# Gate folded into the second mixer's output weights, and three late norms split around the first products

### What is the reference?

```python
def rms_norm(x, g):
    y = x * lax.rsqrt(jnp.mean(x * x, axis=-1, keepdims=True) + NORM_EPS)
    return y * g

# end of first_block, second mixer:
    yx = (o * jax.nn.silu(z)) @ w_out        # 256x1024 @ 1024x1024
    x = x + g_x * yx                         # g_x: one gate value per column
    return rms_norm(x, final_norm_g)

# second_block, layers i = 0, 1:
    hn = rmsnorm(h, mixer_norm[i])
    q, k, v = qkv_heads(hn, w_qkv[i])
    o = stick_breaking_attention(q, k, v) if i % 2 == 0 else moba_attention(q, k, v, rel_bias)
    h = h + jnp.einsum('bsd,de->bse', o, w_o[i])
    hn = rmsnorm(h, ffn_norm[i])
    h = h + (swiglu(hn, w1[j], w3[j], w2[j]) if i % 2 == 0 else moe_swiglu(hn, ...))
```

### Which lines change?

The four units of the second mixer's output weights are multiplied in place (in `raw`) by the gate on GpSimd before ScalarE rounds them, and VectorE then adds the output blocks to the state with no gate product. The order of the last pairs of that output product changes, so that the first half of the columns ends earlier. GpSimd also forms `w_lo` of the second unit of the first attention's weights. In n2, n3 and n4 TensorE turns chunks 0 to 3 first; chunks 4 and 5 are turned after the first group of products and 6 and 7 after the second (at n3 the first two groups are themselves cut in halves). At n2 alone ScalarE takes the squares of the state between chunks 3 and 4, and VectorE its product by the final gain as well.

```diff
@@ -289,7 +289,7 @@
 
     B_VALUES = {j: [(j // 4, j % 4)] for j in range(8)}
     B_OUT = {8: [(0, 0), (0, 1)], 9: [(1, 0), (1, 1)], 10: [(2, 0), (2, 1)], 11: [(3, 0)], 12: [(3, 1)], 13: [(4, 0)],
-             14: [(5, 0)], 15: [(4, 1)], 16: [(5, 1)], 17: [(6, 0), (6, 1)], 18: [(7, 0), (7, 1)]}
+             14: [(5, 0)], 15: [(4, 1)], 16: [(5, 1)], 17: [(6, 0)], 18: [(7, 0), (6, 1), (7, 1)]}
     B_ROUNDS = 2 * PAIRS
 
     B_HALF_SPLITS = [14, 15]
@@ -747,11 +747,9 @@
 
         def late_x(st, cb):
 
-            if st == "n2":
-                return sem("b_x_done"), TT * (cb + 1)
             if st == "n4":
                 return sem("ff_x_done"), TT * (cb + 1)
-            name = {"n3": "o0"}[st]
+            name = {"n2": "b_out", "n3": "o0"}[st]
             return emptied["dve"], emptied_by(group_at[name] + TT * (cb + 1) - 1)[1]
 
         def group_ends(st):
@@ -909,6 +907,8 @@
                     if m not in whole_units:
                         continue
                     act.wait_ge(*raw_landed(m))
+                    if at["b_out"] <= m < at["qkv0"]:
+                        act.wait_ge(sem("weights_gated"), m - at["b_out"] + 1)
                     if splits_before(m) >= NSPLIT:
                         wait_used(act, whole_units[splits_before(m) - NSPLIT])
                     nc.scalar.activation(w_hi[:, split_slot(m), :], raw_unit(m), ACT.Copy).then_inc(hi_ready, 1)
@@ -973,13 +973,13 @@
                         act.wait_ge(*reached(st, "h_full", c // 2 + 1 if l is not None else c + 1))
                     nc.scalar.activation(h_hi[:, c, 0:tiles * P], work[:, c % 2, 0:tiles * P], ACT.Copy).then_inc(stage_sem["h_hi"], 1)
 
-            def late_norm(st, read_before):
+            def late_norm(st, read_before, chunks=range(CH)):
 
                 if read_before is not None:
                     wait_used(act, read_before)
                 if st == "n2":
                     act.wait_ge(sem("mix_gain_ready"), 1)
-                for c in range(CH):
+                for c in chunks:
                     act.wait_ge(*reached(st, "transposed", c + 1))
                     nc.scalar.activation(h_hi[:, c, 0:TOK], late_turned(c), ACT.Copy, scale=late_gain(st, c)).then_inc(stage_sem["h_hi"], 1)
 
@@ -1195,8 +1195,9 @@
             split(at["qkv0"] + 1)
 
             split(at["qkv0"] + 2)
-            late_norm("n2", None)
+            late_norm("n2", None, range(4))
             row_squares("f1", lambda t: xs[:, t, :], late_x("n2", 1), 0)
+            late_norm("n2", None, range(4, CH))
             row_squares("n2", lambda t: work[:, 2 * t:2 * t + 2, :].rearrange("p a n -> p (a n)"), (sem("f1_gained"), 2), 2)
 
             def evac_v(st):
@@ -1407,9 +1408,9 @@
                 for t in range(tiles):
                     nc.vector.tensor_scalar(diag[:, t, :], eye, r[:, t:t + 1], None, ALU.mult).then_inc(stage_sem["diag"], 1)
 
-            def late_norm(st):
-
-                for c in range(CH):
+            def late_norm(st, chunks=range(CH)):
+
+                for c in chunks:
                     dve.wait_ge(*reached(st, "h_hi", c + 1))
                     nc.vector.scalar_tensor_tensor(h_lo[:, c, 0:TOK], late_turned(c), late_gain(st, c), h_hi[:, c, 0:TOK].bitcast(F32),
                                                    ALU.mult, ALU.subtract).then_inc(stage_sem["h_lo"], 1)
@@ -1775,13 +1776,16 @@
 
             attention_b(gate_bx)
             dve.wait_ge(sem("gate_ready"), 6)
-            residual("b_out", "b", 2, lambda t: 0)
-            late_norm("n2")
+            residual("b_out", "b", 2, None)
+            late_norm("n2", range(4))
+            dve.wait_ge(*late_x("n2", 1))
             dve.wait_ge(sem("final_gain_landed"), 16)
             gained = lambda t: work[:, 2 * t:2 * t + 2, :].rearrange("p a n -> p (a n)")
             for t in range(TT):
                 nc.vector.tensor_tensor(gained(t), xs[:, t, :], gate_b[:, 1, :], ALU.mult).then_inc(sem("f1_gained"), 1)
-            split(at["qkv0"] + 2)
+            late_norm("n2", range(4, CH))
+            dve.wait_ge(lo_ready, splits_before(at["qkv0"] + 2))
+            state["split"] = at["qkv0"] + 2
             r = roots("f1", TT)
             dve.wait_ge(*reached("n2", "squares", TT))
             then(nc.vector.scalar_tensor_tensor(stat[:, 6:8], stat[:, 2:4], 1.0 / D, r, ALU.mult, ALU.mult), "dve_step")
@@ -2080,11 +2084,27 @@
             root("n1", 4)
 
             pool.wait_ge(sem("constants_landed"), 32)
+            def gate_unit(n):
+
+                m = at["b_out"] + n
+                pool.wait_ge(*raw_landed(m))
+                pool.wait_ge(sem("gate_ready"), 6)
+                w = raw_unit(m).rearrange("p (c n) -> p c n", c=4)
+                g = gate_b[:, 0, n % 2 * 512:(n % 2 + 1) * 512].unsqueeze(1).broadcast_to([P, 4, 512])
+                nc.gpsimd.tensor_tensor(w, w, g, ALU.mult).then_inc(sem("weights_gated"), 1)
+
             for h in range(HEADS):
+                if h in (6, 8, 10, 12):
+                    gate_unit((h - 6) // 2)
                 pool.wait_ge(sem(f"near_landed_{h % NEAR_RING}"), 64 * (h // NEAR_RING + 1))
                 b = near_bias(h).rearrange("p t (r c) -> p t r c", c=GRID_W)
                 nc.gpsimd.tensor_tensor(b, b, near.unsqueeze(1).unsqueeze(1).broadcast_to([P, TT, GROWS, GRID_W]), ALU.add)\
                   .then_inc(sem("b_bias_ready"), 1)
+            second = at["qkv0"] + 1
+            pool.wait_ge(lo_ready, splits_before(second))
+            pool.wait_ge(hi_ready, splits_before(second + 1))
+            nc.gpsimd.tensor_tensor(w_lo[:, split_slot(second), :], raw_unit(second), w_hi[:, split_slot(second), :].bitcast(F32),
+                                    ALU.subtract).then_inc(lo_ready, 1)
             root("f1", TT)
             root("n2", TT)
             root("n3", TT)
@@ -2183,9 +2203,9 @@
                                                 start=True, stop=True)
                     last.then_inc(stage_sem["transposed"], 1)
 
-            def late_norm(st):
-
-                for c in range(CH):
+            def late_chunks(st, chunks):
+
+                for c in chunks:
                     if c == 0 or c == (2 if st == "n4" else 4):
                         pe.wait_ge(*late_x(st, min(c, 1)))
                     if c >= 4:
@@ -2208,6 +2228,8 @@
                     for half in range(2):
                         for i in range(4):
                             half_group(name, pos, half, i, ("cols", i, TOK), None, st if pos == 0 and i == 0 else None)
+                            if (pos, half, i) in ((0, 0, 0), (0, 0, 1)):
+                                late_chunks(st, (4 + 2 * i, 5 + 2 * i))
                             if (pos, half, i) == spread_at:
                                 spread_root(st)
 
@@ -2582,11 +2604,11 @@
             attention_b()
 
 
-            late_norm("n2")
+            late_chunks("n2", range(4))
             late_linear("qkv0", "n2", (0, 1, 2))
             pe.wait_ge(sem("future_ready"), 1)
             attention_filled("s")
-            late_norm("n3")
+            late_chunks("n3", range(4))
             g0 = group_at["ff"]
 
             def ff_out(j):
@@ -2613,21 +2635,23 @@
                     who, n = emptied_by(g - 2 if j else g0 - 1)
                     pe.wait_ge(emptied[who], n)
                     hi, lo = unit_view(w_hi, m, 8), unit_view(w_lo, m, 8)
-                    for i in range(2):
+                    for i, c0, c1 in ((0, 0, 4), (1, 0, 4), (0, 4, 8), (1, 4, 8)) if g == g0 else ((0, 0, 8), (1, 0, 8)):
                         b = ff_banks(g)[i]
-                        for c in range(CH):
+                        for c in range(c0, c1):
                             if g == g0 and i == 0:
                                 pe.wait_ge(*reached("n3", "h_lo", c + 1))
                             f = slice(i * P, (i + 1) * P)
                             nc.tensor.matmul(b[:], hi[:, c, f], h_both[:, :, c, 0:TOK], start=c == 0, stop=False)
                             ins = nc.tensor.matmul(b[:, 0:TOK], lo[:, c, f], h_hi[:, c, 0:TOK], start=False, stop=c == CH - 1)
+                        if g == g0 and c0 == 0:
+                            late_chunks("n3", (4 + 2 * i, 5 + 2 * i))
                     ins.then_inc(product, 1)
                     if g == g0:
                         spread_root("n3")
                 if j:
                     ff_out(j - 1)
             ff_out(HF - 1)
-            late_norm("n4")
+            late_chunks("n4", range(4))
             late_linear("qkv1", "n4", (0, 1, 0))
             attention_filled("m")
```

### Where does the old version spend its time?

How to read it: one execution, slowest core, us unless ns; L and a number is a source line. 1 busy time by engine, 2 the same in 40 slices (tenths; PEclk the granted TensorE clock), 3 DMA queues, 4 the chain that set the end, 5 groups by cost and what they waited for, 6 DMA issues and landing times.

```text
span 1794.0 us, 38835 instructions
## 1 busy us (share of the span) xinstructions
PE 1706.6 (95%) x17029; PEld 1071.1 (60%) x17029; DVE 701.4 (39%) x1207; ACT 522.5 (29%) x916; POOL 56.2 (3%) x54
## 2 busy tenths in 40 slices
PE   6999999999989999999999999999999999998876
PEld 3776677896668778888876344434535353442313
DVE  3673864335776766666675111011011111110011
ACT  3435844334565655445453000000000000000001
POOL 0120000010200000000000000000000000000000
PEclk9999999999999999999998999999999999999999
DMA  9453035554424745555559999999999999999995
GB/s 340 141 209 120 2 119 204 142 159 95 83 72 162 192 141 188 188 192 189 180 195 396 425 408 399 423 424 425 423 426 423 425 423 425 425 423 426 423 426 226
DMA packets 152399, 498.13 MB, mean 278 GB/s; under 512 B 27624, under 2 KB 54672, under 8 KB 121520
## 3 DMA queue, kind: packets, MB, share of 16 engines
q1 hardware_dynamic: 150272, 491.85, 71.7%
q0 software_dynamic: 912, 3.31, 0.6%
q10 hardware_dynamic: 1056, 0.57, 0.1%
HBM read 494.62 MB, written 1.07 MB: 276 GB/s over the span
## 4 chain that ended last, share of the span: by engine, by line
issue 48%; PE 40%; DVE 6%; ACT 4%; POOL 1%; DMA 0%; ACTq 0%; POOLq 0%; DVEq 0%
PE bank L2124 8%; PE bank L2126 8%; PE bank L2125 8%; PE bank L2622 3%; PE bank L2319 2%; PE bank L2623 2%; DVE w_lo L1329 1%; ACT w_hi L914 1%; PE bank L2368 1%; PE bank L2354 1%; PE bank L2148 1%; PE bank L2182 1%; PE bank L2251 1%; PE bank L2400 1%; PE bank L2469 1%
## 5 line engine op out<-in xcount | busy, mean ns | idle before, releaser
L1329 DVE TENSOR_TENSOR w_lo<-raw,w_hi 128x2048 fp32r<-128x2048 f32 x97 | 221.0, 2289 | 168.3 <-ACT w_hi L914 168.3
L914 ACT ACTIVATE w_hi<-raw 128x2048 fp32r<-128x2048 f32 x98 | 185.8, 1908 | 128.8 <-PE bank L2126 86.1
L1989 DVE TENSOR_TENSOR act_s<-act_s,bank 128x384 f32<-128x384 f32 (+1 forms) x40 | 22.7, 617 | 419.9 <-PE bank L2736 419.9
L2124 PE MATMUL bank<-h_both,w_hi 128*128 128x256 f32 (+1 forms) x480 | 153.2, 319 | 2.9 <-DVE w_lo L1329 2.8
L2736 PE MATMUL bank<-ring_top,xe 128*32 128x512 f32 (+1 forms) x1440 | 144.7, 546 | 5.9 <-DMA ring_top<-in_e_w 5.4
L2125 PE MATMUL bank<-h_both,w_hi 128*128 128x256 f32 (+1 forms) x480 | 150.3, 313 | 0.0
L2126 PE MATMUL bank<-h_both,w_lo 128*128 128x256 f32 (+1 forms) x480 | 150.2, 313 | 0.0
L2736 PE MATMUL bank<-ring_h,xe 128*32 128x512 f32 (+1 forms) x1280 | 125.8, 540 | 4.7 <-DMA ring_h<-in_e_w 4.7
L1277 ACT ACTIVATE act_s<-bank 128x384 f32<-128x384 f32 (+1 forms) x40 | 19.1, 543 | 367.6 <-PE bank L2736 367.6
L2622 PE MATMUL bank<-h_both,w_hi 128*128 128x512 f32 x352 | 123.3, 394 | 1.0 <-DVE w_lo L1329 1.0
L2124 PE MATMUL bank<-w_hi,h_both 128*128 128x512 f32 x288 | 115.1, 400 | 0.4 <-DVE h_both L1456 0.4
(11 more groups left out here) (352 smaller groups left out, 2482.2 us busy)
## 6 DMA issues: line engine op xcount, KB each, us to landing
ring_w<-in_e_w SPq DMA_DIRECT2D x72, 1024.0 KB, 25.4
ring_top<-in_e_w SPq DMA_DIRECT2D x56, 1024.0 KB, 23.9
ring_h<-in_e_w SPq DMA_DIRECT2D x40, 1024.0 KB, 22.9
raw<-in_w SPq DMA_DIRECT2D x33, 1024.0 KB, 5.2
ring_low<-in_e_w SPq DMA_DIRECT2D x32, 1024.0 KB, 21.8
raw<-in_w_qkv SPq DMA_DIRECT2D x24, 1024.0 KB, 5.1
ring_top<-in_e_w SPq DMA_DIRECT2D x32, 768.0 KB, 24.1
ring_h<-in_e_w SPq DMA_DIRECT2D x32, 768.0 KB, 23.0
```

The lines of the kernel that those rows point to most:

```text
L914: nc.scalar.activation(w_hi[:, split_slot(m), :], raw_unit(m), ACT.Copy).then_inc(hi_ready, 1)
L1329: nc.vector.tensor_tensor(w_lo[:, split_slot(m), :], raw_unit(m), w_hi[:, split_slot(m), :].bitcast(F32), ALU.subtract).then_inc(lo_ready, 1)
L1989: ins = nc.vector.tensor_tensor(act_s[:, t, 0:width], act_s[:, t, 0:width], bank[3 + t][:, 0:width], ALU.mult)
L2124: nc.tensor.matmul(out_, a_hi, b_hi, start=start, stop=False)
```

### How fast was the old version?

| | before |
|---|---|
| time, median of 3 runs | 1797.74 us (1796.43 to 1799.08) |
| the profiled execution's span | 1794.0 us |
| mean granted TensorE clock | 0.993 |
| TensorE busy | 1706.6 us (95%) |
| VectorE busy | 701.4 us (39%) |
| ScalarE busy | 522.5 us (29%) |
| GpSimd busy | 56.2 us (3%) |
| start of the first product after n2 | 526.34 us |
| start of the first product after n3 | 652.17 us |
| start of the first product after n4 | 842.55 us |

### What was expected?

TensorE was taken to bound this part, standing still only between an old hidden state's end and the next norm. Terms -2.9 + 2.6 + 0.4 = +0.1 us gave 1797.8 us, range 1794.2 to 1801.2.

### Did it help?

New time over old: 1.0039, so close to no change.

| | before | after |
|---|---|---|
| time, median | 1797.04 us (6 runs) | 1802.95 us (6 runs) |
| ratio after/before | | 1.0039, 95% interval 1.0029 to 1.0049 |
| span of the profiled execution | 1794.0 us | 1803.5 us |
| GpSimd busy | 56.2 us | 78.4 us |

The kernel is slower: the medians differ by 5.9 us, and the ratio of the table comes to 7.0 us. That is outside the forecast range, on the side to which the forecast gave one chance in ten.

A forecast was written before the change was run, and what follows sets the result against it.

The forecast's parts named there:

- n2: Norm between second mixer and first attention: products start earlier; of some 5 us only about 2.9 reach the end.
- n3: Norm before the dense feed-forward: squares wait for turns put behind the first products; all that follows shifts, 2.6 us lost.
- n4: Norm before the second attention: the same delay of the squares, mostly in slack, about 0.4 us lost.
- five passes over weights in GpSimd's idle time: GpSimd during the second mixer: its five passes over weights lie in idle time and were expected to cost nothing.
- The low clock after that wait: Before the dense feed-forward: the longer wait could bring the low clock there too; named only as a risk.
- its way to slower: GpSimd's 10 us split of the second weight unit cancels the gain, plus low clock before feed-forward: 1802.8 us; slower 0.10.

### Why was the prediction wrong?

**The main cause: GpSimd's passes were not free.** The forecast was that five passes over weights in GpSimd's idle time (four that multiply by the gate, one that forms a `w_lo`) cost nothing. The gate passes, 4.5 to 4.8 us each, hold VectorE: a scaling of probabilities that takes 0.49 us took 2.59 and 3.64 us when it started within a pass, and ended each time 0.28 us after the pass. VectorE's softmax steps are on the path of the second mixer, where TensorE waits for the transposed probabilities, so the mixer took 104.77 us instead of 97.93. TensorE stood still for 5.1 us of that; behind two such waits its granted clock was 0.50 for some 3 us, and its matmuls took 1.7 us longer. With only the gate passes left out, and ScalarE's wait for them, the mixer took 98.21 us, and the whole kernel was 2.0 us above before instead of 5.9. With only the gate part put into the kernel before, it took 104.70 us, and the kernel 5.5 us more than before. That is the failed step: an engine was judged by its idle time, and not by what its instructions keep from another engine. The trace before had the sign of it, a scaling of 1.51 us instead of 0.48 that ended 0.29 us behind a near-bias addition on GpSimd.

The Trainium skill, page "SBUF — State Buffer", section "Who interferes with whom", states that VectorE and GpSimd share one pair of SBUF ports under an exclusive lock that the holder keeps for the whole instruction, and that single-source VectorE instructions in a 2-port mode contend, as do those with two SBUF inputs when the GpSimd instruction reads SBUF. By that rule, the traces agree: scalings from SBUF to SBUF (2.59 us for 0.49) and a subtraction of two SBUF operands (3.90 us for 0.43) were held to just behind the end of the pass, and the maximum over PSUM kept its 0.69 us within one. The traces show the hold in the other direction as well: a 128x512 pass of the near bias takes 1.27 us, and 2.90 us where it meets VectorE's weight split.

Smaller GpSimd instructions did not help. With each pass cut in four, single scalings were held about 1 us at most, but more instructions were held. VectorE's time in the mixer fell by 2.4 us, TensorE's standstill by only 0.7, and longer stretches of low clock took back 1.3: the mixer took 105.45 us, and the kernel was 5.2 us above before. The mixer's figures are of the slowest of its ten executions.

**n2: right, nearly to size.** The forecast was that the products would start some 4 us earlier and that the chain of squares, root, diagonal and two weight splits would let only 2.9 us through. The first product came 1.45 us behind the last of the mixer instead of 5.54, with the clock full where it had been at 0.53. The stretch from the mixer's last `att_b_lo` to the copy of n2's spread root fell from 23.46 to 20.04 us, 3.4 us. TensorE then waited 1.59 us for the first evacuation. With the gate passes left out and n3 and n4 turned whole, this gain stood alone and the kernel was 3.3 us faster than before (1792.8 us). With only the gate part in the kernel before, n2 shortened by 2.7 us, so most of it comes from there: the dropped gate products, the changed order of the last pairs, and a clock that was full there too. But in that kernel a low granted clock (0.72 over six us) followed TensorE's wait for the first evacuation, and 1.5 us went again. With n2 split the clock stayed full in that place.

**n3: right in cause and size.** The forecast was 2.6 us, because the squares wait for turns that were put behind products. ScalarE's last chunk ended 2.65 us later (counted from the copy of n2's root), and the stretch grew by 2.64 us; TensorE waited 1.21 us for the diagonal and 1.49 us for the weight split behind it. The low clock after that wait was named as a risk and left out of the sum: the granted clock was 0.69 for the four us from 668, matmuls took 0.63 us instead of 0.39, and a further 0.7 us went in the feed-forward.

**n4: right in cause, too small.** Forecast was 0.4 us. Feed-forward and n4 together took 2.36 us more, of which some 0.7 us is that clock, which leaves 1.7. The second attention gave back 0.96 us against before, and 0.6 us against the three profiled kernels whose n4 is whole (112.64 to 112.68 us there, and 112.06 here), so 0.7 to 1.1 us is what reached the routing. With the squares taken between chunks 3 and 4 at both norms, the root and the diagonal made before VectorE's chunks 4 to 7, and everything else as changed, both stretches went back to the values of before (121.52 and 191.43 us). So it was the place of the squares, root and diagonal that cost the time, and not the split of turns and products.

**The sum.** In the traces: +6.84 in the mixer, -3.42, +2.64, +2.36, -0.96 and +0.08 us, 7.5 us, and 1.96 us ahead of the mixer that go with two spells of low clock which other executions lack. The medians differ by 5.9 us, with an interval of 5.2 to 8.8 from the ratio. The forecast's sum of +0.1 us lacks the mixer above all. That its way to slower, 1802.8 us (its terms add up to 1802.7), came near to the measured 1803.0 us is chance: it had one GpSimd pass of 10 us cost 3 us behind the mixer, where that pass took 4.61 us, and none of the gate passes within it.

**What stays open.** GpSimd's split of the second weight unit also met VectorE: two gain products took 3.79 us where they took 2.35. No run had that split on VectorE with n2 split, so what it cost isn't known. Nor is the share of ScalarE's wait for the gated weights in the mixer's loss (1.09 us once) known apart from that of the holds. It was not tried to place the gate passes where VectorE works from PSUM or stands idle.

### What carries over to other kernels?

Before work is moved to an idle GpSimd, look at which VectorE instructions run beside it: in these traces those that scale or combine SBUF operands were held until the GpSimd instruction ended, and on a short softmax chain that is more than the work saved (here four gate products of 0.69 us against 6.8 us). Cutting the passes smaller didn't cure it; running them in another stage might.

Where turns of a norm are put between products, take the reduction for its root before the late turns, on ScalarE and VectorE alike. A chain that sits behind the last turn moves with it, even if the products themselves have lost nothing.

### What was not expected of the hardware?

A hold works both ways and lengthens the instruction in the trace, so it shows as a long VectorE instruction and not as a wait: 3.90 us for a 0.43 us subtraction in one execution, while the mixer of the same code took 103.73, 104.77 and 109.22 us in three executions. The times spread with it: ten executions with only the gate part put into the kernel before lay between 1797.46 and 1808.76 us, and ten of the changed kernel without the passes between 1795.98 and 1799.67 us.

Two waits of nearly the same length at the same place ended differently: behind 1.78 us, with the gate part alone, the granted clock was 0.72 over six us; behind 1.59 us, in the changed kernel, it was 1.00, and so it was behind 1.54 to 1.59 us in the five other profiled kernels whose n2 is split. Before the first of them the clock had been full for 18 us, from 526 us on. No run here shows what decides between the two.
